# A weight ring that passes over one slot in two chunks of each FFN layer

### What does this kernel compute?

```python
def swiglu(h, w_gate, w_up, w_down):
    return (jax.nn.silu(h @ w_gate) * (h @ w_up)) @ w_down
...
    cq = rmsnorm(h @ w_dq, q_norm_g)
    ckv_full = h @ w_dkv
...
        y = rmsnorm(h, attn_norm_g[i])
        ... # y = conv_module(y) in layer 0, mla(y) in layer 1
        h = h + y
        h = h + swiglu(rmsnorm(h, ffn_norm_g[i]), ffn_w_gate[i], ffn_w_up[i], ffn_w_down[i])
```

### What was edited?

Where 182 groups are no multiple of four, the ring now passes over one slot at D0 of chunk 3 and at D0 of chunk 6 in each layer, so that the last four down groups have slots 0, 1, 2, 3 of `w_hi`, `w_lo` and `raw`, and the first four MLA groups the same. MLA's group j then waits for down group j, where before MLA's groups 0, 1, 2, 3 waited in `w_hi` for down groups 2, 3, 0, 1 and in `raw` for 0, 3, 1, 2. In the last chunk D2 and D3 trade their raw slots and the order of their loads.

```diff
+F_SKIPS = tuple(range(3, 3 + 3 * (-F_ALL % RING), 3))
...
-F_RAW_LAST = {**F_RAW, Q2: 3, G3: 4, U3: 3, D2: 4, D3: 1}
-F_RAW_DOWN = (0, 2, 3, 1)
+F_RAW_LAST = {**F_RAW, Q2: 3, G3: 4, U3: 3, D2: 1, D3: 4}
...
     if q >= F_LAST:
-        return F_RAW_DOWN[q - F_LAST]
+        return q - F_LAST
...
 def f_w(q):
-    return q % RING
+    return (q + sum(q >= f_pos(c, D0) for c in F_SKIPS)) % RING
...
                 elif G_DQ <= g < G_DQ + RING:
-                    wait_f_lo(sp, 0, F_LAST + F_RAW_DOWN.index(g - G_DQ))
+                    wait_f_lo(sp, 0, F_LAST + g - G_DQ)
...
-                for p in (Q2, G3, D3, U3, D2):
+                for p in (Q2, G3, D2, U3, D3):
                     part(c, p)
...
                 if G_DQ <= g < G_DQ + RING:
-                    wait_f_used(act, 0, F_LAST + (f_w(g - G_DQ - F_LAST)))
+                    wait_f_used(act, 0, F_LAST + g - G_DQ)
...
                         if l == 1:
-                            wait_f_lo(act, l, f_pos(c, D2))
+                            wait_f_lo(act, l, f_pos(c, D3))
```

### Where does the old version spend its time?

The page is one execution under the profiler, slowest core; times in us unless marked ns, Lnnn a source line. Parts: engine busy times, 40 slices in busy tenths (PEclk is TensorE's granted clock), DMA queues, the critical chain, the costliest instruction groups (busy, mean ns, idle before and its releaser), DMA issues.

```text
span 2011.4 us, 25061 instructions
## 1 busy us (share of the span) xinstructions
PE 1959.9 (97%) x9934; PEld 1672.8 (83%) x9934; DVE 1621.0 (81%) x1782; ACT 1143.5 (57%) x1140; POOL 223.4 (11%) x187
## 2 busy tenths in 40 slices
PE   7999799999999999999979999999999999999998
PEld 7999788788888888888868998888888888888886
DVE  7999896888888888888746775488888888888885
ACT  5898644555555555555534554355555555555553
POOL 0555200100011000110001000000110001100002
PEclk9999899999999999999989999999999999999999
DMA  9999364899989999889634534659989899999982
GB/s 278 258 264 260 100 218 144 246 256 278 261 222 242 266 273 271 229 226 270 217 126 145 159 125 143 209 186 261 240 229 266 267 271 238 233 260 263 279 222 114
DMA packets 253830, 453.37 MB, mean 225 GB/s; under 512 B 18708, under 2 KB 60444, under 8 KB 251420
## 3 DMA queue, kind: packets, MB, share of 16 engines
q1 hardware_dynamic: 207968, 349.73, 50.1%
q0 software_dynamic: 44256, 98.57, 28.5%
q10 hardware_dynamic: 1500, 3.61, 0.5%
HBM read 435.10 MB, written 2.10 MB: 217 GB/s over the span
## 4 chain that ended last, share of the span: by engine, by line
PE 83%; DMA 9%; DVE 4%; ACT 2%; issue 2%; SPq 0%; POOL 0%; ACTq 0%; DVEq 0%; POOLq 0%
PE ps L1768 80%; DMA raw<-in_conv_w_pw_dram 4%; DMA w_lo<-raw 3%; DVE w_lo L1158 1%; DMA raw<-in_ffn_w_up_dram 1%; PE ps L2009 1%; ACT w_lo L750 1%; DVE w_lo L1153 0%; PE ps L2263 0%; PE ps L2264 0%; PE ps L2244 0%; PE ps L1818 0%; DMA resid<-in_x_dram 0%; ACT w_hi L745 0%; SPq L547 0%
## 5 line engine op out<-in xcount | busy, mean ns | idle before, releaser
L1158 DVE TENSOR_TENSOR w_lo<-raw,w_hi 128x2048 fp32r<-128x2048 f32 x224 | 509.1, 2289 | 147.2 <-ACT w_hi L895 147.2
L895 ACT ACTIVATE w_hi<-raw 128x2048 fp32r<-128x2048 f32 x224 | 426.0, 1915 | 344.2 <-PE ps L1768 187.5
L1768 PE MATMUL ps<-w_hi,x_hi 128*128 128x512 f32 x1168 | 456.2, 391 | 1.9 <-DVE x_lo L1343 1.0
L1768 PE MATMUL ps<-w_hi,x_lo 128*128 128x512 f32 x1168 | 454.7, 389 | 0.0
L1768 PE MATMUL ps<-w_lo,x_hi 128*128 128x512 f32 x1168 | 454.7, 389 | 0.0
L1768 PE MATMUL ps<-w_hi,a_hi 128*128 128x512 f32 (+1 forms) x768 | 293.2, 382 | 1.4 <-DVE a_lo L1443 1.2
L1768 PE MATMUL ps<-w_lo,a_hi 128*128 128x512 f32 (+1 forms) x768 | 292.4, 381 | 0.0
L1768 PE MATMUL ps<-w_hi,a_lo 128*128 128x512 f32 (+1 forms) x768 | 292.3, 381 | 0.0
L1768 PEld LDWEIGHTS ps<-w_hi,x_hi 128*128 128x128 f32 x1168 | 219.5, 188 | 48.9 <-DVE x_lo L1185 1.4
L1768 PEld LDWEIGHTS ps<-w_hi,x_lo 128*128 128x128 f32 x1168 | 219.4, 188 | 45.9
L1768 PEld LDWEIGHTS ps<-w_lo,x_hi 128*128 128x128 f32 x1168 | 219.5, 188 | 45.3
(11 more groups left out here) (241 smaller groups left out, 2998.0 us busy)
## 6 DMA issues: line engine op xcount, KB each, us to landing
raw<-in_ffn_w_down_dram SPq DMA_DIRECT2D x66, 1024.0 KB, 8.2
raw<-in_ffn_w_up_dram POOLq DMA_DIRECT2D x60, 1024.0 KB, 8.9
raw<-in_ffn_w_gate_dram SPq DMA_DIRECT2D x50, 1024.0 KB, 6.6
raw<-in_ffn_w_up_dram SPq DMA_DIRECT2D x48, 1024.0 KB, 6.4
row_bc<-in_ffn_w_gate_dram SPq DMA_DIRECT2D x38, 1024.0 KB, 6.3
raw<-in_conv_w_pw_dram SPq DMA_DIRECT2D x64, 512.0 KB
row_bc<-in_ffn_w_down_dram SPq DMA_DIRECT2D x22, 1024.0 KB, 5.9
b<-in_ffn_w_up_dram SPq DMA_DIRECT2D x40, 512.0 KB, 5.5
```

The lines of the kernel that those rows point to most:

```text
L895: act.activation(f_w_tile(w_hi, l, q), f_raw_tile(l, q), ACT.Copy).then_inc(f_hi_done, 1)
L1158: dve.tensor_tensor(f_w_tile(w_lo, l, q), f_raw_tile(l, q), hi32(f_w_tile(w_hi, l, q)), ALU.subtract).then_inc(f_lo_done, 1)
L1768: ins = pe.matmul(dst, lhsT, rhs, start=first and n == 0, stop=last and n == len(pairs) - 1, skip_group_check=skip)
```

### How fast was the old version?

| | before |
|---|---|
| median of 3 | 2016.46 us (2012.94 to 2017.42) |
| profiled execution, its time | 2013.22 us |
| its span | 2011.4 us |
| granted TensorE clock, share of full | 0.992 |
| PE busy | 1959.9 us (97%) |
| DVE busy | 1621.0 us (81%) |
| ACT busy | 1143.5 us (57%) |

### What was predicted before the run?

The prediction took TensorE to bound both FFNs. From 2016.46 us it took off 11.3 us of waiting at layer 0's end and added 4.8 us for four late D0 products, giving 2010 us, range 2004.5 to 2015.

### Did it help?

The edit hardly moved the run time (-0.48%).

| | before | after |
|---|---|---|
| median | 2012.22 us (6 runs, 2010.90 to 2017.42) | 2005.12 us (6 runs, 2001.44 to 2006.77) |
| span of the profiled execution | 2011.4 us | 2004.9 us |
| mean granted clock | 0.992 | 0.995 |

The ratio is 0.9952, with a 95% interval of 0.9943 to 0.9962: about 9.7 us less (7.6 to 11.5). The size is less sure than the direction. The two medians of the table lie 7.1 us apart; against the 26 runs of the kernel before that were taken beside the experiments (median 2014.29 us, 2010.68 to 2019.27) the changed kernel's median lies 9.2 us lower. The three runs ahead of the prediction had given 2016.46 us. Every run of the changed kernel is faster than every run of the kernel before.

What follows compares the result with a forecast made beforehand.

Steps and rivals of the forecast that it cites:

- The idle time at the layer's end: End of layer 0's FFN: nearly all of TensorE's 11.3 us of waiting for residual sums comes back.
- The loads of MLA's weights: End of layer 0's FFN: these loads move earlier too, so they shouldn't replace the wait for residual sums.
- The price: Chunks 3 and 6 of each layer: D0's later split costs TensorE about 1.2 us each time, 4.8 us in all.
- the gain at the layer's end: End of layer 0's FFN: earlier MLA splits let sums follow their own products, counted as 11.3 us less.
- The sum: Whole kernel: 2016.46 - 11.3 + 4.8 = 2010 us.
- The way to end slower: Four ring places: a shorter ring delays loads and sums, 4 us each, 16 us in all, giving 2021 us; slower: 0.08.

### Why was the prediction right on the direction and short on the size?

The main cause of the measured outcome is the end of layer 0's FFN. With four slots, MLA's first weight split there had to wait for the third of the last four down groups, and its second for the fourth. VectorE, in its program order, held the residual sums back behind its own half of each split (`w_lo`), and TensorE, which needs the sums, twice stood idle for 5.6 us; behind each wait it worked on for a while at half clock. The change lets the two splits wait for the first and the second down group. When ScalarE's two old waits were put back in the changed kernel, and nothing else, it became 14.9 us slower (ratio to the kernel before 1.0026 in place of 0.9952). Against this stand 5.2 us (3.0 to 7.5), by which that kernel is slower than the one before: the price of four places where the ring passes over a slot. That leaves the measured 9.7 us (7.6 to 11.5).

- **The idle time at the layer's end: right.** It was said that nearly all of TensorE's 11.3 us of waiting for residual sums would come back. The wait is gone from the changed kernel's profile, and came back as 11.3 us, 2 waits, when the old condition was put back.
- **The loads of MLA's weights: right.** They were said not to replace the wait. TensorE waits for nothing between 940 and 1080 us of the changed kernel.
- **The price: right in mechanism and nearly in size.** It was said that D0's split moves behind R1's end, that VectorE's chain up to `a_lo` follows, and that TensorE loses about 1.2 us at each of four places, 4.8 us in all. The trace has waits of 1.4, 1.1, 1.2 and 1.1 us. By the timed kernels the four places cost 5.2 us where the old waits were put back, and 5.8 us against a kernel that has the early splits without them; eight more places cost 10.3 us.
- **The step that failed: the gain at the layer's end was taken as the idle time alone, 11.3 us.** It was 14.9 us with the four places in the ring and 15.5 us without any, and 14.97 us between the profiled executions before and after the change, from the first last-down sum to MLA's first latent. The term left out, put at nothing without a reason, is what follows the waits: 14.97 - 11.25 = 3.7 us, most of it the clock. It fell to 0.50 in each of the two waits, and TensorE worked on for 3 to 4 us at 0.42 to 0.43 us from one matmul to the next in place of 0.22 to 0.23 us. When 22 throwaway matmuls filled most of each wait in the kernel before, the clock stayed at 1.00 there, the same stretch took 2.6 us less in the profile, and the kernel 4.0 us (2.0 to 6.0) less. The last 1 us or so is not the clock by itself: with the clock up and the sums still late, TensorE waited for another late operand of VectorE's (0.48 us). The page of before held the hint: its mean clock was 0.992, and the slice with the two waits shows a clock of 8 tenths between slices of 9.
- **The sum.** 6.5 us less was forecast (2016.46 - 11.3 + 4.8). With the missing term it is -11.3 - 3.7 + 4.8 = -10.2 us, against a measured -9.7 us (7.6 to 11.5 less). The forecast of 2010 us lies above all six runs (2001.44 to 2006.77 us). The median of 2005.12 us is inside the stated 2004.5 to 2015 us, near its fast end. Two errors put the forecast too high: the missing term, and the base, a median of three runs at 2016.46 us, which was about 4 us over the 2012.22 us of six. By the two medians alone, 7.1 us apart, the base would be nearly the whole miss; that the gain was larger than forecast rests on the ratio, on the 14.9 us of the old waits put back, and on the 15.5 us by which MLA's slots, numbered two further on with no place passed over, beat the kernel before.
- **The way to end slower: wrong.** A shorter ring was feared to delay loads and sums, at 4 us a place. With twelve places in place of four, each of the eight more cost 1.3 us.

The Trainium skill, "TensorE: Matmul & The Clock Gate", section "What's actually happening", says of this clock that "the default state is throttled, and activity releases the throttle". The traces agree: 1.00 where throwaway matmuls kept TensorE at work, 0.50 in the same places where it waited. The same page, section "Wait — 56ns, not 53.3ns?", gives 426.7 ns from start to start for 512 columns at the low clock and 215.7 ns at the high one; the trace agrees at the low clock with 0.42 to 0.43 us, while 0.22 to 0.23 us at the full clock is longer than the page's figure, and the measurement decides for this kernel.

### What carries over to other kernels?

Where a ring of buffers runs on from one stage into the next, check whose release the first group of the next stage waits for: if it is not the oldest, every engine that works in program order holds its later work back with it. The count of a stage's groups modulo the ring can be repaired by a shorter ring in some places, at a price at each, or by numbering the next stage's slots from where the ring stands, which here had the whole gain (15.5 us) with no price to be seen. And when TensorE's idle time is priced, read the granted clock of the stretch behind it: removing two waits of 5.6 us here shortened the layer's end by 7.5 us each.

### What did the runs show of the hardware?

The granted clock can be kept up by work whose result nobody reads: 22 matmuls of 512 columns (5.15 us) in a wait of 5.6 us left 0.60 us of idle time and a clock of 1.00, while the empty wait was followed by 0.50. The eight transposes behind it took 1.09 us and not 1.97 us. Short waits left it alone: in the kernel whose ring passes over a slot at six places in each layer, the window from 450 to 520 us has two waits for `a_lo` (1.12 and 1.43 us), and its granted clock is 1.00:

```profile
450.00:520.00 70.00, 67.46 (x300) 55.35 (x300) 58.77 (x48) 40.30 (x33) 5.13 (x4) 1.00 0.91 251
```
